# Head normalization of four tiles at a time: sums in 32-row strips, one inversion, copies through GpSimd's queue

## The chip, the cores and the metric

The kernel runs on one core of one Trainium2 chip, in one launch, in float32. The metric is device time in microseconds of that core; lower is better. A time is the median of several runs.

## The reference

Two transformer blocks are computed one after the other on 512 tokens of 1024 features (the first also on 256 context tokens). The first has two layers, each with a projection into query, key and value heads, three branches (global attention, window attention, a short convolution), gates, an output product and an expert stage (16 experts). The second has one layer with two attentions. What matters here is what happens to every query and key tile before its attention: each head of 64 features is normalized and rotated.

```python
def rmsnorm(x, g):
    x32 = x.astype(jnp.float32)
    y = x32 * lax.rsqrt(jnp.mean(x32 * x32, axis=-1, keepdims=True) + EPS)
    return (y * g.astype(jnp.float32)).astype(x.dtype)

def apply_rope(x, cos, sin):
    half = HEAD_DIM // 2
    ...
    x1, x2 = x[..., :half], x[..., half:]
    return jnp.concatenate([x1 * c - x2 * s, x2 * c + x1 * s], axis=-1)

q = rmsnorm(p_q.reshape(B, n, n_heads, HEAD_DIM), qg)
if rope is not None:
    q = apply_rope(q, *rope)
```

Context keys and queries are normalized and not rotated.

## The kernel before

Activations lie with features on the partitions and tokens on the columns. A query or key **tile** is 128 features, that is two heads, by 768 tokens (512 latent and 256 context) or by 512. Layer 0 of the first block has ten tiles of 768. Layer 1 has two key tiles of 768 and eight query tiles of 512. The second block (in the code l = 2) has thirteen tiles of 512: one key tile "ka", four "qa", four "kb", four "qb".

The order of all work is a list of jobs per layer, PLAN, written by `plan_layer` and `plan_second`; each engine walks the same list and does its own part of each job. `pipelined` (L365) lays the head jobs between the projections. Per tile:

- "qk": PE multiplies (8 steps of 128 features, L1076). ACT squares the PSUM result into `squares[n % 2]`. DVE copies the result to its place (L2396) and so frees the PSUM slot. There are three such slots, used in turn, so the projection after next but one needs this copy.
- "hs": PE sums the squares of each head with a 128x128 matrix of ones in blocks (`C_HEAD`, L1341). All 64 rows of a head then hold the same sum. ACT takes the root into `roots[n % 2]`, DVE inverts it (L2404) and multiplies the tile by gain and inverted root (L2406).
- "swap": ACT's queue issues four DMAs of 32 partitions each (L1983), which copy the tile with the two halves of each head exchanged into a turn term.
- "rot": DVE multiplies the turn term by the sines and the tile by the cosines and adds (L2416 to L2418).

Behind the tiles come the value jobs "v" (L1204), two in a layer and three in the second block. Then comes attention. A unit "S" is the scores of two heads for 128 tokens (PE L1355), copied with mask and row minimum by DVE (L2582); "E" is the exponential on ACT; "T" turns the result round on PE (L1367) and a copy by ACT (L2079) or DVE (L2606) takes it out. The two score areas of PSUM are freed by DVE, so PE cannot multiply the second unit's scores before DVE has copied the first's. The last rotation of a layer stands in the list behind the second unit.

DVE and ACT issue in order and wait on semaphores. SP's queue loads weights into a ring of six chunks of 1 MB as PE frees them. GpSimd's queue has little to do in these stages: in layer 0 it clears a sum buffer in memory with six stores of 512 KB (L1810), once the first key tile is rotated.

The buffers of the old scheme:

```python
roots = [rs, pr[:, 1, :]]
squares = [sq, pr[:, 2, :]]
...
act.dma_start(turn_terms[l][n % 2][to], t[at:at + HD // 2]).then_inc(s_swapped[n % 2], 16)
```

Of the kernel before, what the change touches and what calls it, by code (L numbers as in the profile page):

```python
# [100 lines left out]
def program(nc, x, c, ctx_in, c_ctx, w_ada, b_ada, g_mix, g_ffn, w_in, qg_a, kg_a, qg_b, kg_b, sink_b, conv_w,  # L101
            w_branch, w_out, w_router, w_e_gate, w_e_up, w_e_down, norm_gain_2, w_in_2, q_norm_a_2, k_norm_a_2,
            sinks_a_2, q_norm_b_2, k_norm_b_2, w_out_2, consts, out):
    with ExitStack() as stack:
# [58 lines left out]
        roots = [rs, pr[:, 1, :]]  # L163
        squares = [sq, pr[:, 2, :]]
        turn_terms = [[b.rearrange("p (c f) -> p c f", c=2) for b in (pr[:, 0, 0:NX], merged[:, 4 * NT:4 * NT + NX])]] * 2
        turn_terms.append([pr[:, 0, 0:NX].rearrange("p (c f) -> p c f", c=2), pr[:, 0:2, NX:NT]])
# [198 lines left out]
        def pipelined(l, jobs):  # L365

            order, sums, rots, swaps = [], [], [], []
            for j in jobs:
                order.append(j)
                if swaps:  # L370
                    order.append(("swap",) + swaps.pop(0))
                while len(rots) > 1:
                    order.append(rots.pop(0))
                if sums:
                    t = sums.pop(0)
                    order.append(("hs",) + t)
                    rots.append(("rot",) + t)
                    swaps.append(t)
                if j[0] == "qk":
                    sums.append(j[1:])  # L380
            order += [("swap",) + t for t in swaps] + rots
            for t in sums:
                order += [("hs",) + t, ("swap",) + t, ("rot",) + t]
            return order
# [63 lines left out]
        def plan_layer(l):  # L448
# [17 lines left out]
            attention, last = attention_order(l), first.pop()  # L466
            assert last == last_rot(l, 1)
            attention.insert(attention.index(("S", l, 1)) + 1, last)
# [22 lines left out]
        def event(name, keys):  # L491
            return Count(sem(name), keys)
# [22 lines left out]
        qn_ready = event("head_normed", of("hs"))  # L515
        q_ready = event("head_rotated", of("rot"))
        s_swapped = [sem(f"head_halves_swapped{n}") for n in range(2)]
        rots = of("rot")
        rot_number = {j[1:]: n for n, j in enumerate(rots)}
# [418 lines left out]

        def halves(w):
            return [(0, 512)] + ([(512, w)] if w > 512 else [])  # L940

        def qk_dest(l, name):
# [3 lines left out]
            return {"ka": k2a, "qa": q2a, "kb": k2b, "qb": q2b}[name[:2]][:, int(name[2:] or 0), :]  # L946

# [48 lines left out]
        def _(pe):  # L996
# [131 lines left out]
            def run(j):  # L1128
# [67 lines left out]
                elif kind == "v":  # L1196
# [3 lines left out]
                    n, nt = (P, 6) if l < 2 else (P, 4) if j[2] == 0 else (CH, 4)  # L1200
                    b = begin(j)
# [132 lines left out]
                elif kind == "hs":  # L1334
# [3 lines left out]
                    need(qsq_ready, ("qk",) + j[1:])  # L1338
# [5 lines left out]
                elif kind in ("swap", "rot"):  # L1344
# [421 lines left out]
        def _(pool):  # L1766
# [35 lines left out]

            load_params(pool, 1)
            pool.memset(clear, 0.0).then_inc(s_clear, 1)
            pool.dma_start(wr[:, :, :], w_router[0].rearrange("(k p) e -> p k e", p=P)).then_inc(s_router, 16)
            pool.wait_ge(s_clear, 1)
            pool.wait_ge(q_ready.sem, q_ready.at["rot", 0, "ka"])
            for t in range(NT // P):
                st, r = ("x", t * P) if t < NX // P else ("c", t * P - NX)
                pool.dma_start(sums[st][r:r + P, :], clear).then_inc(s_zeroed, 16)  # L1810
            for l in range(DEPTH):
                if l == 1:
                    pool.wait_ge(oT_ready.sem, oT_ready.at["O", 1, 2 * TILES[1] - 1])
# [27 lines left out]
                else:  # L1841
                    for i in range(1, ROUNDS):
                        pool.wait_ge(piece_full.sem, piece_full.at["in", i - 1, KD - 1])
                        fetch_rows(1, i, (0, 1))

# [38 lines left out]
        def _(act):  # L1884
# [59 lines left out]
            def run(j):  # L1944
# [19 lines left out]
                elif kind == "qk":  # L1964
                    w = width(l, j[2])
                    n = hs_number[("hs",) + j[1:]]
                    b = A.read(j)
                    if n >= 2:
                        A.read(hs_of[l][n - 2])
# [894 lines left out]
```

## Time and profile before

| | us |
|---|---|
| median of 3 runs | 3043.26 (3042.82 to 3045.39) |
| the profiled execution | 3041.93 |
| its span | 3039.8 |
| PE busy | 2926.5 (96%) |
| DVE busy | 1115.6 (37%) |
| ACT busy | 622.8 (20%) |
| GpSimd busy | 78.3 (3%) |

The span is one execution from its first to its last instruction. The chain that ended last runs through PE for 87% of it, through DMA for 7% and through DVE for 3%. The stages that the change touches are three: the projections of layer 0 from about 44 to 183 us, of layer 1 from about 1585 to 1693, and of the second block from about 2717 to 2847, each with the start of the attention behind it.

### The profile page before, as it was taken

How to read it: one execution, taken by the hardware profiler on the slowest of the kernel's cores; microseconds unless marked ns; L12 is line 12 of the kernel's file. 1: busy time of each engine (PE TensorE's matmuls, PEld its weight loads, DVE VectorE, ACT ScalarE, POOL GpSimd, SP SyncE). 2: the span in 40 equal slices, each digit the busy share in tenths (PEclk: the TensorE clock that was granted, in tenths of full speed). 3: DMA queues.
4: the chain of work that ended last, by engine and by line, in shares of the span. 5: the costliest groups of instructions: out<-in, count | busy, mean ns of one | idle time of the engine just before them, and what ended most of it. 6: DMA issues, size and time to landing. Idle time of an engine off the chain costs nothing.

```text
span 3039.8 us, 33448 instructions
## 1 busy us (share of the span) xinstructions
PE 2926.5 (96%) x13265; PEld 1464.3 (48%) x13265; DVE 1115.6 (37%) x1678; ACT 622.8 (20%) x1157; POOL 78.3 (3%) x92
## 2 busy tenths in 40 slices
PE   7999999999999999999999999999979998999999
PEld 4565655555555222222234655677433333334547
DVE  4764546566614000000147554334121110138352
ACT  3145530000002110101022453111011101021161
POOL 1000000000000001102000000000000000000000
PEclk9999999999999999999999999999989999999999
DMA  8230013443523899999971201223489999974300
GB/s 256 66 94 15 15 38 129 174 165 125 165 78 111 355 374 396 368 401 349 364 208 38 80 28 30 74 83 90 180 337 417 418 418 418 418 227 114 83 1 28
DMA packets 252321, 587.50 MB, mean 193 GB/s; under 512 B 64280, under 2 KB 143912, under 8 KB 231048
## 3 DMA queue, kind: packets, MB, share of 16 engines
q1 hardware_dynamic: 237072, 554.02, 49.4%
q0 software_dynamic: 7680, 22.62, 2.5%
q10 hardware_dynamic: 7416, 8.71, 1.2%
q8 instruction: 108, 1.77, 0.2%
q14 instruction: 45, 0.37, 0.0%
HBM read 561.44 MB, written 15.21 MB: 190 GB/s over the span
## 4 chain that ended last, share of the span: by engine, by line
PE 87%; DMA 7%; DVE 3%; issue 1%; ACT 1%; SPq 1%; ACTq 0%; DVEq 0%; POOL 0%; POOLq 0%
PE ps L1076 26%; PE ps L1527 10%; PE ps L1651 7%; PE ps L1539 5%; PE ps L1141 5%; PE ps L1096 5%; PE ps L1191 5%; PE ps L1367 3%; PE ps L1355 3%; PE ps L1401 3%; PE ps L1204 2%; PE ps L1588 2%; PE ps L1165 2%; DMA ring<-in_w_e_up 1%; DMA ring<-in_w_e_down 1%; PE ps L1341 1%
## 5 line engine op out<-in xcount | busy, mean ns | idle before, releaser
L1076 PE MATMUL ps<-hT,ring 128*128 128x512 f32 (+1 forms) x1696 | 604.5, 514 | 3.5 <-ACT hT L1889 3.4
L1076 PEld LDWEIGHTS ps<-hT,ring 128*128 128x128 f32 x1696 | 321.9, 191 | 276.0 <-issue 251.9
L1527 PE MATMUL ps<-ring,hT 128*64 128x512 f32 x992 | 235.9, 605 | 3.0 <-DMA ring<-in_w_e_up 3.0
L1141 PE MATMUL ps<-hT,ring 128*128 128x512 f32 (+1 forms) x448 | 181.5, 533 | 0.7 <-DVEq L1874 0.7
L1651 PE MATMUL ps<-ring,hT 128*64 128x512 f32 x640 | 157.6, 602 | 17.4 <-DMA ring<-in_w_e_down 10.0
L1889 ACT ACTIVATE prob<-prob,nms 128x768 f32<-128x768 f32 (+5 forms) x224 | 159.2, 711 | 14.9 <-DVE nms L2582 4.5
L1191 PE MATMUL ps<-merged,ring 128*128 128x512 f32 (+1 forms) x384 | 142.7, 526 | 3.1 <-issue 3.1
L1367 PE MATMUL ps<-con,prob 128*128 128x128 f32 x872 | 140.1, 283 | 3.5 <-DVE merged L2606 1.6
L1076 PE MATMUL ps<-obuf,ring 128*128 128x512 f32 (+1 forms) x384 | 142.1, 523 | 0.0
L1367 PEld LDWEIGHTS ps<-con,prob 128*128 128x128 f32 x872 | 96.4, 140 | 91.8 <-issue 78.8
L1889 ACT ACTIVATE prob<-ps 128x768 f32<-128x768 f32 (+2 forms) x55 | 36.7, 667 | 490.7 <-PE ps L1076 418.9
L2732 DVE TENSOR_TENSOR qbuf<-qbuf,ps 128x1536 f32<-128x1536 f32 x8 | 14.0, 1754 | 335.1 <-ACT qbuf L1889 335.1
L1527 PEld LDWEIGHTS ps<-ring,hT 128*64 128x64 f32 x992 | 63.4, 137 | 145.3 <-issue 144.5
L1539 PE MATMUL ps<-ring,hT 128*32 128x512 f32 x992 | 121.1, 598 | 0.5 <-ACT hT L1889 0.5
L2794 DVE SCALAR_TENSOR_TENSOR xT<-ps,mod,xT 128x512 f32<-128x512 f32 x40 | 30.0, 751 | 245.2 <-PE ps L1588 244.6
L2079 ACT COPY merged<-ps 128x512 f32<-128x512 f32 (+1 forms) x128 | 71.5, 559 | 169.7 <-PE ps L1367 129.8
L1191 PEld LDWEIGHTS ps<-merged,ring 128*128 128x128 f32 x384 | 71.2, 190 | 70.5 <-issue 67.4
L1651 PE MATMUL ps<-obuf,hT 128*64 128x512 f32 x232 | 99.2, 603 | 5.1 <-DMA vbuf<-in_w_e_down 3.5
L1355 PE MATMUL ps<-kbuf,obuf 64*128 64x256 f32 (+2 forms) x576 | 100.9, 464 | 3.0 <-DVEq L1874 1.0
L1076 PEld LDWEIGHTS ps<-obuf,ring 128*128 128x128 f32 x384 | 72.4, 190 | 62.8 <-issue 59.5
L2582 DVE CUSTOM_DVE_ANT_0 prob<-ps,zero 128x768 f32<-128x768 f32 (+1 forms) x80 | 68.1, 851 | 88.6 <-PE ps L1355 81.0
L1651 PEld LDWEIGHTS ps<-ring,hT 128*64 128x64 f32 x640 | 49.6, 138 | 105.1 <-issue 104.4
(368 smaller groups left out, 3675.1 us busy)
## 6 DMA issues: line engine op xcount, KB each, us to landing
ring<-in_w_e_gate SPq DMA_DIRECT2D x79, 1024.0 KB, 15.4
ring<-in_w_e_up SPq DMA_DIRECT2D x65, 1024.0 KB, 14.4
ring<-in_w_e_down SPq DMA_DIRECT2D x60, 1024.0 KB, 13.5
ring<-in_w_in SPq DMA_DIRECT2D x49, 1024.0 KB, 6.1
ring<-in_w_ada SPq DMA_DIRECT2D x48, 1024.0 KB, 6.7
merged<-in_w_e_up SPq DMA_DIRECT2D x25, 1024.0 KB, 14.8
merged<-in_w_e_down SPq DMA_DIRECT2D x19, 1024.0 KB, 12.6
merged<-in_w_e_gate SPq DMA_DIRECT2D x18, 1024.0 KB, 16.0
```

Source lines behind the costliest of these rows:

```text
L1076: mm = pe.matmul(ps[:, b + a:b + e], lhs[:, k, :], rhs[:, k, a:e], start=k == 0, stop=k == nk - 1)
L1096: mm = pe.matmul(ps[:, bank:bank + HALF], lhs[:, k, :], rhs[:, k, :], start=first and k == 0, stop=k == 3, skip_group_check=not first)
L1141: mm = pe.matmul(ps[:, BANK[SIDE]:BANK[SIDE] + hi - lo], ring3(slot)[:, k, m % 2 * P:(m % 2 + 1) * P], h3[:, k, lo:hi], start=k == 0, stop ...
L1191: mm = pe.matmul(ps[:, b:b + e - a], w[:, k, :], m3[:, k, a:e], start=k == 0, stop=k == KD - 1)
L1355: mm = pe.matmul(ps[:, b[a] + c0:b[a] + c0 + w], q[r, u["g"], u["q0"]:u["q0"] + P], k[r, u["kj"], k0:k0 + w], start=True, stop=True)
L1367: mm = pe.transpose(ps[:, o:o + P], scored(j[1], j[2], a, u)[:, m * P:(m + 1) * P], ident)
L1401: mm = pe.matmul(out_, v(tiles[m], col), exp_, start=m == 0, stop=m == len(tiles) - 1, tile_position=(0, a * HD))
L1527: mm = pe.matmul(ps[e * CX:(e + 1) * CX, b + h * 512:b + (h + 1) * 512], lhs, second_weights(slot_of[sub], e, h), start=k == 0, stop=k == ...
L1539: mm = pe.matmul(ps[q:q + CC, b + 1024:b + 1536], lhs, second_weights(slot_of[k % 2], e, h), start=k == 0, stop=k == KD - 1, tile_position ...
L1651: mm = pe.matmul(to, lhs[:, k - 1 + j, s0:s0 + CX], second_weights(own[e], j, h), start=k + j == 1, stop=k + j == KD, tile_position=(0, e ...
L1889: return sc.activation(o, i, f, **kw)
L2079: A.do(sc.copy(*turned_to(j)), tb_done[r], j)
```

## The change

Tiles are normalized four at a time, in groups that the code calls quads, in the order of their projections: four, four and two tiles in layers 0 and 1, four, four, four and one in the second block.

- Head sums: each tile's squares lie in a row of their own (`squares[0..3]`). The stationary matrix is only 32 columns wide, 16 for each head, and the four tiles write their sums into four strips of 32 partitions of one PSUM area. All rows of a head within a strip are equal.
- One root and one inversion serve the group, in two pieces: columns 0 to 512, and 512 to 768 where tiles are wide.
- "spread", on GpSimd's queue: one DMA per tile copies its strip of 32 rows of the inverted roots out to 128 rows, each row four times, into `inverse_roots`.
- "nrm", on DVE: a scaling per tile, after all copies of the group have landed.
- "swap", on GpSimd's queue: after the group's last scaling, four DMAs for each run of like tiles, with whole rows of 512 tokens. For layer 0's first group that is 12 DMAs, for its second 8, for its last 4.
- "rot": three DVE passes per tile, after all swaps of the group have landed.

The group's sums go behind the next tile's projection, its scalings behind the one after, its rotations behind the third. In layers 0 and 1 the last group's rotations are taken behind the second attention unit: two tiles, where it was one.

```diff
+        squares = [pr[:, r, :] for r in range(4)]
+        by_tile = merged[:].rearrange("p (r t) -> p r t", t=NT)
+        inverse_roots = [by_tile[:, 0:4, :]] * 2 + [obuf[:, 0:4 * NX].rearrange("p (r t) -> p r t", t=NX)]
+        turn_terms = [by_tile[:, 4:8, 0:NX]] * 2 + [obuf[:, 4 * NX:8 * NX].rearrange("p (r t) -> p r t", t=NX)]
...
         def pipelined(l, jobs):
...
+                if made % 4 == 0 or made == len(tiles):
+                    n = (made - 1) // 4
+                    quad = tiles[4 * n:made]
+                    sums = [("hs", l, n), ("spread", l, n)]
+                    normed = [("nrm",) + t for t in quad] + [("swap", l, n)]
+                    rots = [("rot",) + t for t in quad]
+                    if made == len(tiles) and l < 2:
+                        for stages in waiting:
+                            order += sum(stages, [])
+                        waiting = [[sums + normed]]
+                        late = rots
+                    else:
+                        waiting.append([sums, normed, rots])
...
-                    for a, e in halves(width(*j[1:])):
-                        mm = pe.matmul(ps[:, b + a:b + e], con[:, C_HEAD:C_HEAD + P], squares[hs_number[j] % 2][:, a:e],
-                                       start=True, stop=True)
+                    for a, e in halves(NT):
+                        for r, t in enumerate(quads[j]):
+                            if width(*t) >= e:
+                                mm = pe.matmul(ps[32 * r:32 * (r + 1), b + a:b + e], con[:, C_HEAD + HD - 16:C_HEAD + HD + 16],
+                                               squares[r][:, a:e], start=True, stop=True, tile_position=(0, 32 * r))
...
+            def spread_and_swap(quad):
+
+                l = quad[1]
+                pool.wait_ge(inverted.sem, inverted.at[quad])
+                col = NT if hs_number[quad] % 2 == 0 else 0
+                for r, t in enumerate(quads[quad]):
+                    w = width(*t)
+                    root_rows = bass.AP(sqrs, 32 * r * 2 * NT + col, [[2 * NT, 32], [0, P // 32], [1, w]])
+                    pool.dma_start(inverse_roots[l][:, r, 0:w], root_rows).then_inc(s_spread, 16)
+                pool.wait_ge(qn_ready.sem, qn_ready.at[("nrm",) + quads[quad][-1]])
+                if before_quad[quad]:
+                    pool.wait_ge(q_ready.sem, q_ready.at[("rot",) + quads[before_quad[quad]][-1]])
+                for a, e in kinds(quad):
+                    tiles = tiles_from(*quads[quad][a], e - a)
+                    for r in range(0, P, HD // 2):
+                        to, at = slice(r, r + HD // 2), r + HD // 2 if r % HD == 0 else r - HD // 2
+                        pool.dma_start(turn_terms[l][to, a:e, :], tiles[at:at + HD // 2]).then_inc(s_swapped, 16)
...
-                        act.dma_start(turn_terms[l][n % 2][to], t[at:at + HD // 2]).then_inc(s_swapped[n % 2], 16)
...
-                    V.do(v.reciprocal(root[:, 0:w], root[:, 0:w]))
+                    root, parts = roots[hs_number[j] % 2], summed(j)
+                    for r, a, e in parts:
+                        ins = v.reciprocal(root[r, a:e], root[r, a:e])
...
+                elif kind == "nrm":
+                    dve.wait_ge(s_spread, spread_at[quad_of[j[1:]]])
                     t = qk_dest(*j[1:])[:, 0:w]
-                    V.do(v.scalar_tensor_tensor(t, t, gain_col(*j[1:]), root[:, 0:w], ALU.mult, ALU.mult), qn_ready, j)
+                    V.do(v.scalar_tensor_tensor(t, t, gain_col(*j[1:]), inverse_roots[l][:, place_of[j[1:]], 0:w], ALU.mult, ALU.mult),
+                         qn_ready, j)
...
-                    dve.wait_ge(s_swapped[n % 2], 16 * (P // (HD // 2)) * (n // 2 + 1))
+                    dve.wait_ge(s_swapped, swap_at[quad_of[j[1:]]])
```

How the list moves the work is seen on DVE. Before, the last instructions of layer 0 ahead of the first scores (L2582, scores written to `prob`) are those of the tile before the last, which was rotated there, with the inversion and scaling of the last tile:

```order
L2404 RECIPROCAL prob<-prob 128x768 [waits root_ready,head_rotated]
L2406 SCALAR_TENSOR_TENSOR obuf<-obuf,pv,prob 128x768 [waits dve_step]
L2416 TENSOR_TENSOR prob<-prob,con 128x512 [waits head_halves_swapped0,head_normed]
L2417 TENSOR_TENSOR obuf<-obuf,con 128x512 [waits dve_step]
L2418 TENSOR_TENSOR obuf<-obuf,prob 128x512 [waits dve_step]
L2582 ISA prob,nms<-ps,zero 128x768 [waits psum_full0,head_rotated]
```

Now, at the same place, between the last rotation of the second group and the first scores:

```order
L2497 TENSOR_TENSOR merged<-merged,con 128x512 [waits head_halves_swapped,head_rotated]
L2498 TENSOR_TENSOR obuf<-obuf,con 128x512 [waits dve_step]
L2499 TENSOR_TENSOR obuf<-obuf,merged 128x512 [waits dve_step]
L2481 RECIPROCAL sq_rs<-sq_rs 64x512 [waits root_ready,head_rotated]
L2481 RECIPROCAL sq_rs<-sq_rs 64x256 [waits dve_step]
L2489 SCALAR_TENSOR_TENSOR obuf<-obuf,pv,merged 128x768 [waits head_roots_spread,head_roots_inverted]
L2489 SCALAR_TENSOR_TENSOR obuf<-obuf,pv,merged 128x768 [waits head_roots_spread,head_normed]
L2663 ISA prob,nms<-ps,zero 128x768 [waits psum_full0,head_normed]
```

The scaling of the last pair, with its wait for the copies (`head_roots_spread`), stands ahead of the first scores, and what it waits for starts only after the inversion just above it.

On PE, before, from the projection of layer 0's ninth tile on (L1076), each tile's sum (L1341) follows the next tile's projection:

```order
L1076 MATMUL ps<-hT,ring 128x512 x8
L1076 MATMUL ps<-hT,ring 128x256 x8
L1341 MATMUL ps<-prob,con 128x512
L1341 MATMUL ps<-prob,con 128x256
L1076 MATMUL ps<-hT,ring 128x512 x8
L1076 MATMUL ps<-hT,ring 128x256 x8
L1341 MATMUL ps<-sq_rs,con 128x512
L1341 MATMUL ps<-sq_rs,con 128x256
L1204 MATMUL ps<-ring,hT 128x128 x48
L1341 MATMUL ps<-prob,con 128x512
L1341 MATMUL ps<-prob,con 128x256
L1204 MATMUL ps<-ring,hT 128x128 x48
```

Now, from the same projection on:

```order
L1124 MATMUL ps<-hT,ring 128x512 x8
L1124 MATMUL ps<-hT,ring 128x256 x8
L1393 MATMUL ps<-prob,con 32x512 x4
L1393 MATMUL ps<-prob,con 32x256 x4
L1124 MATMUL ps<-hT,ring 128x512 x8
L1124 MATMUL ps<-hT,ring 128x256 x8
L1254 MATMUL ps<-ring,hT 128x128 x48
L1393 MATMUL ps<-prob,con 32x512 x2
L1393 MATMUL ps<-prob,con 32x256 x2
L1254 MATMUL ps<-ring,hT 128x128 x48
```

The sums of tiles five to eight stand behind the ninth projection, those of the last two between the value jobs, where the sum of the last tile stood before.

## Rows read from the trace of the kernel before

**Rows 1.** Windows, layer 0's projections: span, busy time (instructions) by engine, PE's clock, DMA share, GB/s.
```profile
76.00:152.00 76.00, 76.00 (x235) 44.38 (x234) 56.17 (x38) 11.97 (x14) 3.17 (x6) 1.00 0.21 66
```

**Rows 2.** Timeline of PE, layer 0: start us, duration us, engine, line, operation, tiles, count.
```profile
64.96 1.45 PE L1341 MATMUL ps<-sq_rs,con 128*128 128x512 f32 x4
66.25 10.48 PE L1076 MATMUL ps<-hT,ring 128*128 128x512 f32 x32
76.57 1.45 PE L1341 MATMUL ps<-prob,con 128*128 128x512 f32 x4
...
159.13 10.88 PE L1204 MATMUL ps<-ring,hT 128*128 128x128 f32 x96
169.85 1.46 PE L1341 MATMUL ps<-prob,con 128*128 128x512 f32 x4
```

**Rows 3.** Timeline of PE, second block's projections.
```profile
2732.61 1.02 PE L1341 MATMUL ps<-prob,con 128*128 128x512 f32 x2
2733.47 7.31 PE L1204 MATMUL ps<-ring,hT 128*128 128x128 f32 x64
2741.15 1.10 PE L1341 MATMUL ps<-sq_rs,con 128*128 128x512 f32 x2 [0.37 <-ACTq L1874]
...
2833.14 13.98 PE L1204 MATMUL ps<-ring,hT 128*128 128x256 f32 x64
```

**Rows 4.** DVE's groups in layer 1's projections: shapes, count, busy us, mean ns, idle before.
```profile
L2404 DVE RECIPROCAL sq_rs<-sq_rs 128x512 f32<-128x512 f32 x4 | 13.4, 3354 | 1.3 <-ACT sq_rs L1889 1.2
...
L2404 DVE RECIPROCAL sq_rs<-sq_rs 128x768 f32<-128x768 f32 x1 | 5.0, 4953 | 0.2 <-ACT sq_rs L1889 0.2
...
L2417 DVE TENSOR_TENSOR obuf<-obuf,con 128x512 f32<-128x512 f32 x7 | 4.8, 692 | 0.2
...
L2406 DVE SCALAR_TENSOR_TENSOR obuf<-obuf,pv,prob 128x512 f32<-128x512 f32 x4 | 3.0, 752 | 0.1
...
L2406 DVE SCALAR_TENSOR_TENSOR kbuf<-kbuf,pv,prob 128x768 f32<-128x768 f32 x1 | 1.0, 1018 | 0.0
```

**Rows 5.** Timeline of DVE, start of layer 0's attention.
```profile
184.73 0.96 DVE L2582 CUSTOM_DVE_ANT_0 prob<-ps,zero 128x768 f32<-128x768 f32 x1 [1.97 <-PE ps L1355]
...
191.40 0.69 DVE L2416 TENSOR_TENSOR merged<-merged,con 128x512 f32<-128x512 f32 x1 [0.67 <-DMA merged<-obuf]
...
193.58 0.69 DVE L2606 COPY merged<-ps 128x512 f32<-128x512 f32 x1
```

**Rows 6.** Timelines of PE and DVE, layer 1: its first head sum, and DVE's first scores.
```profile
1599.82 1.02 PE L1341 MATMUL ps<-sq_rs,con 128*128 128x512 f32 x2
...
1695.36 0.96 DVE L2582 CUSTOM_DVE_ANT_0 prob<-ps,zero 128x768 f32<-128x768 f32 x1 [3.57 <-PE ps L1355]
```

**Rows 7.** Timeline of PE, start of layer 0's attention: second unit's scores, a turn.
```profile
187.05 1.56 PE L1355 MATMUL ps<-kbuf,obuf 64*128 64x512 f32 x8 [0.53 <-DVEq L1874]
...
194.42 0.63 PE L1367 MATMUL ps<-con,prob 128*128 128x128 f32 x4 [0.68 <-DVE merged L2606]
```

**Rows 8.** Timeline of PE, experts of layer 0: matmuls into strips of 32 rows.
```profile
1104.36 1.92 PE L1539 MATMUL ps<-ring,hT 128*32 128x512 f32 x16
```

**Rows 9.** GpSimd's six stores: issue ns min/median/max, start us; then time to landing.
```profile
L1810 POOL DMA_DIRECT2D expert_sums_x<-qbuf x4: 532/534/557, 93.2 to 94.8; - x4
...
DMA to landing us min/median/max: 3.0/5.2/7.3
```

**Rows 10.** Landing of ACT's swaps: from 76 to 170 us, then the last four.
```profile
DMA to landing us min/median/max: 1.9/2.0/3.7
...
DMA to landing us min/median/max: 6.3/6.4/6.6
```

**Rows 11.** Windows: in the stores, around one tile's swaps, and the ring's refill.
```profile
95.00:100.00 5.00, 5.00 (x21) 3.80 (x20) 3.74 (x2) 0.01 (x1) 1.39 (x3) 1.00 0.99 379
160.00:165.00 5.00, 5.00 (x47) 5.00 (x46) 4.65 (x4) 0.90 (x1) 0.00 (x0) 1.00 0.23 56
183.00:200.00 17.00, 15.33 (x74) 8.32 (x75) 9.96 (x18) 9.98 (x18) 0.00 (x0) 1.00 1.02 324
```

More of the change, by code:

```diff
@@ L365, in pipelined @@
         def pipelined(l, jobs):
-            order, sums, rots, swaps = [], [], [], []
+            tiles = [j[1:] for j in jobs if j[0] == "qk"]
+            order, waiting, made = [], [], 0
             for j in jobs:
                 order.append(j)
[L370 to L384, printed above, removed]
+                for stages in waiting:
+                    order += stages.pop(0)
+                waiting = [stages for stages in waiting if stages]
+                if j[0] != "qk":
+                    continue
+                made += 1
+                if made % 4 == 0 or made == len(tiles):
[5 more added lines that the diff above has]
+                    if made == len(tiles) and l < 2:
+                        for stages in waiting:
+                            order += sum(stages, [])
[3 more added lines that the diff above has]
+                        waiting.append([sums, normed, rots])
+            assert not waiting
+            return order + late if l < 2 else order
         SHORT = ("rb", "rr", "lg")
@@ L514, in program, with kinds @@
         qsq_ready = event("head_square_ready", of("qk"))
[L515 removed]
+        inverted = event("head_roots_inverted", of("hs"))
+        qn_ready = event("head_normed", of("nrm"))
         q_ready = event("head_rotated", of("rot"))
[L517 to L519 removed]
+        s_spread = sem("head_roots_spread")
+        s_swapped = sem("head_halves_swapped")
+        quads, quad_of, place_of = {}, {}, {}
+        for n in range(3):
+            tiles = [j[1:] for j in PLAN[n] if j[0] == "qk"]
+            for at, t in enumerate(tiles):
+                quad_of[t], place_of[t] = ("hs", n, at // 4), at % 4
+                quads.setdefault(("hs", n, at // 4), []).append(t)
+        def kinds(quad):
+            out = []
+            for r, t in enumerate(quads[quad]):
+                if out and t[1][:-1] == quads[quad][r - 1][1][:-1] and t[1][-1].isdigit():
+                    out[-1][1] = r + 1
+                else:
+                    out.append([r, r + 1])
+            return out
+        swap_at, spread_at, before_quad = {}, {}, {}
+        swaps, spreads, quad_before = 0, 0, None
+        for j in of("hs"):
+            before_quad[j], quad_before = quad_before, j
+            swaps += len(kinds(j)) * P // (HD // 2) * 16
+            spreads += len(quads[j]) * 16
+            swap_at[j], spread_at[j] = swaps, spreads
         v_ready = event("values_ready", of("v"))
@@ L937, in width, with summed @@
             return NT if l == 0 or (l == 1 and name in ("ka", "kb")) else NX
+        def summed(quad):
+            wide = [r for r, t in enumerate(quads[quad]) if width(*t) == NT]
+            return [(slice(0, 32 * len(quads[quad])), 0, NX)] + ([(slice(32 * wide[0], 32 * (wide[-1] + 1)), NX, NT)] if wide else [])
         def halves(w):
```

83 lines of the change are left out of this document (50 added, 33 removed).

## The prediction

> **What bounds the kernel now.** I read the windows first: from 76 to 152 us, the projections of layer 0, PE is busy all the time at the full granted clock (1.00, the level of 2.4 GHz), DVE for 56 of 76 us, the DMA engines a fifth of it [rows 1]. So an instruction taken from PE in a projection is worth its own time, as long as nothing later comes late. Then PE's timeline: in layer 0 a projection of 768 tokens takes 10.3 us (from 66.25 to 76.57) and the head sum ahead of it 1.29 (from 64.96) [rows 2]. A sum of 512 tokens takes 0.86 (2732.61 to 2733.47) [rows 3], and a projection of 512 then two thirds of the wide one, 6.88. Then DVE's side: a reciprocal takes 4.95 us for 768 columns and 3.35 for 512, the scaling 1.02 or 0.75, one rotation three passes of 0.69 [rows 4]. In layers 0 and 1 DVE waits 1.97 and 3.57 us for the first scores, which it takes at 184.73 and 1695.36 [rows 5, 6]. The second pair of scores can be multiplied only when DVE has emptied the banks of the first: PE waits for DVE at 187.05 and for DVE's copy at 194.42 [rows 7]. From DVE's first scores on, a late DVE is a late PE.
>
> **What it takes from PE.** 33 head sums are now made: 12 wide ones (1.29) and 21 narrow ones (0.86), 33.5 us. Instead there are ten groups, whose matmuls write 32 output rows each, side by side. Whether four of these run at once is shown by the experts' 128*32 matmuls: 16 records of 512 columns in 1.92 us, the tail of the last included [rows 8]; a matmul is two records, as the four of a wide head sum show (rows 2: 1.45 us for two matmuls), so four of them take some 0.95 and not 3.4. A group costs 1.4 wide and 0.95 narrow, 11 us in all. PE's own gain is 22 us: 8.7 in layer 0, 6.0 in layer 1, 7.4 in the second block.
>
> **What it puts on the path.** Now DVE scales a tile only after its inverted root was copied out by GpSimd's queue, and rotates only after all tiles of the group were scaled and their halves copied. DVE works in order, so both waits stand in front of everything behind them. Both are hidden while PE projects the next tiles; behind the last group of a layer there are only the two value jobs, 10.7 us each [rows 2].
>
> The prices of the copies have no row of their own. On this queue six stores of 512 KB, 0.53 apart, landed 3.0 us after the issue for the first and 7.3 for the last [rows 9]: 3.0 for one and 1.4 for each further 512 KB. By that four copies of 384 KB (layer 0) take 5.8 us, four of 256 KB 4.4. That is the low end. The copies read only 32 partitions; the only transfers that do so are the swaps, which moved 56 GB/s at a share of 0.23, or 243 GB/s at a full share, against 379 of the stores [rows 11]: 1.57 MB and 1.05 MB at that pace, with 1.6 us around them (3.0 less 1.4), are 8.1 and 5.9 us. I take the middle, 7.0 and 5.2, since the copies' pieces of 2 or 3 KB lie between the swaps' 1 KB and the stores' 4. The eight swaps of a group pay 7 x 0.53 for issue [rows 9] and 2.3 to land (2.0 is the median of today's, of half the bytes [rows 10]), 6.0; twelve where key tiles come singly, 8.1. Then there is the company: when SP refills the ring after the value jobs, the DMA engines are full for 17 us [rows 11], and a 64 KB swap took 6.4 us instead of 2.0 [rows 10]. So a copy in that stretch pays 4.4 more, and one that meets the single chunk after the first value job 1.5 (my choice between nothing and the 1.7 by which one swap of the quiet stretch was late, 3.7 against 2.0).
>
> Ports bear on these copies too. The Trainium skill (SBUF — State Buffer, Door 1: The DMA port swizzle) says that a transfer on partitions 0 to 31 uses half of the DMA ports, with 189 GB/s measured for 1 MiB; as an estimate by it, four copies of 384 KB take some 8.3 us instead of 7.0. No row here has such a copy.
>
> **Layer 0.** The second group is summed behind the ninth tile. That tile's product ends at 64.96 + 7 x 10.32 + 1.4 = 138.6, the sums at 140.0; square and root take 2.2, the reciprocal in two pieces 5.1: 147.3. Copies 7.0, four scalings 4.2, swaps 6.0 + 1.5, four rotations 8.7: 174.7. Only now the roots of the last two tiles are inverted, 5.1; their two copies (3.7 by the low rule, 0.6 over it, and 3.7 of the ring's 4.4, since its refill is half over by then) 8.0, two scalings 2.1: DVE takes its first scores at about 189.8, where it took them at 184.73: 5.0 late. PE itself is through the value jobs at 173.1 and stands some 14 us. Then two rotations stand in front of the copy at 193.58 [rows 5] instead of one: 2.2 more, of which a wait of 0.67 is filled. Layer 0: **+6.5**, the 8.7 included.
>
> **Layer 1.** Here a group of four takes DVE longer than PE. Two tiles are done where today's first sum stands (1599.82 [rows 6]); two wide ones, a narrow one and the first group's sums bring 1599.8 + 2 x 10.32 + 6.88 + 1.4 = 1628.7; roots 2.2, reciprocals 5.1, copies 6.0 (two of them wide), scalings 3.7, twelve swaps 8.1, rotations 8.7: 1662.5. Two bank copies 1.5, reciprocal 3.4, copies 5.2, scalings 3.2, swaps 7.5, rotations 8.7: 1692.0. The last pair: 3.4, copies 7.0 (3.0 and 4.0 for the ring), scalings 1.6: 1704.0, against 1695.36 [rows 6]: 8.6 late, and 1.5 for the second rotation. Layer 1: **+10.1**.
>
> **Second block.** The groups cost DVE and the queue some 30 us for PE's 28.4, but a bank comes free some 4 us before PE needs it again, and behind the last group lie a value job and four gate projections, from 2833.14 on [rows 3]. I leave the loss at nothing; if this cover is gone, PE waits for a bank by what the group is longer, 2 to 5 us. The gain is 7.4 and the waits around the old sums (the first value job and its wait of 0.37 fill 7.68 us, from 2733.47 to 2741.15, where a product of as many columns takes 6.88 [rows 3]; 0.4 more at the others, an estimate). Second block: **-8.6**.
>
> Nothing else costs: ACT loses 132 swap issues, none of them on PE's path; the last four of a layer ran beside DVE's first scores. The stores of zeros move behind 12 swaps, from 93 to about 130, and the convolution that waits for them comes far in the attention. The stages between are bound by PE or by weights whose loads follow PE's progress, so a delay goes through.
>
> **Sum:** 6.5 + 10.1 - 8.6 = +8.0. The profiled execution took 3041.93 (span 3039.8), so 3049.9; the median of the runs is 1.3 above it, well within what I can tell. I say **3050**. Below 0.2%, 6 us, a difference is not told from none.
>
> **Rivals.**
> 1. *The copies land at their unloaded price.* Copies 5.8 and 4.4, no company on the rings. Layer 0: 1.2 + 1.5 + 4.3 less, -0.5. Layer 1: 0.9 + 0.8 + 1.5 + 4.0 less, +2.9. With -8.6: 3041.9 - 6.2 = 3035.7 with everything free; with half of it about 3043. It decides at 8 us of copy time less than my sum: from there on the kernel is not slower. For it: groups earlier in a projection meet empty rings. Against it: the swap of 6.4 us stands exactly where the last pair's copies will [rows 10]. Chance 0.27.
> 2. *Copies from 32 partitions run at half the pace*, because a source of 32 partitions feeds only a part of the engines' pace. Against the low rule that adds 4.2 us for four wide copies and 2.8 for four narrow ones, where I have put 1.2 and 0.8: over the five on the path +10, so about 3060. For it: the 243 GB/s, itself no limit that the row proves. Against it: the swaps had four pieces of 1 KB where a copy has one of 2 or 3. The rule on ports in the paragraph above is the skill's form of this rival. Chance 0.13.
> 3. *All of PE's gain shows.* If copies and swaps together cost under 8 us from the eighth tile on in layer 0 instead of 22, DVE is ready at 175 when PE is: 3041.9 - 22 + 3 for the rotations, 3023. Against it: the issue of eight swaps alone takes 4 us, and no landing is under 1.9 [rows 9, 10]. Chance 0.05.
> 4. *It doesn't do what it says:* the four matmuls run one after another, 0.86 each. PE gains nothing, layers 0 and 1 keep DVE's chain a few us later, the second block loses its 7.4: about 3060. Rows 8 speak against it. Chance 0.03.
>
> **How the numbers follow.** My case has 0.52; its own spread, a few us on each of seven copies, is 3042 to 3058, of which 0.12 lies within 6 us of before. Rival 1 gives 0.09 to faster and 0.18 to the same, rival 2 and 4 0.16 to slower, rival 3 0.05 to faster: faster 0.14, same 0.30, slower 0.56. The range takes in rival 1 nearly whole and rival 2 at half: 3036 to 3062.
>
> **What would show it.** In the new profile: groups of head sums with eight records of 512 columns in about 0.95 us, PE's busy time some 20 us less; PE idle 12 to 16 us in front of the second pair of scores in layers 0 and 1, ended by DVE, and DVE in turn waiting for DMA in front of the scaling; the first scores on DVE some 14 us (layer 0) after PE has made them; in the second block PE without gaps and 8 us shorter. I am wrong if DVE's wait for the last pair's copies is 3 us and not 7, if four copies land in under 5 us in layer 0, or if PE waits in the second block.

## The result, and the profile after

The changed kernel took 3068.97 us (median of 4 runs, 3067.39 to 3070.51) against 3044.32 for the kernel before: a ratio of 1.0081, interval 1.0064 to 1.0099. I had said 3050 and at most 3062. Its profiled execution took 3068.83 us, with a span of 3066.9, 27.1 over the old span.

Where the 27 us arose is read from the starts of a few instructions that stand in both kernels. In the kernel before, the timeline of PE has these: the first turn of denominators in layer 0's attention, the first projection of layer 1, the first turn in its attention, the first projection of the second block, and the first turn in its attention.

```profile
214.26 0.60 PE L1373 MATMUL ps<-con,sq_rs 128*128 128x128 f32 x4
...
1585.55 0.70 PE L1076 MATMUL ps<-hT,ring 128*128 128x512 f32 x1 [0.72 <-ACT hT L1889]
...
1724.82 0.60 PE L1373 MATMUL ps<-con,sq_rs 128*128 128x128 f32 x4
...
2717.55 7.03 PE L1076 MATMUL ps<-merged,ring 128*128 128x512 f32 x16
...
2897.12 0.60 PE L1373 MATMUL ps<-con,sq_rs 128*128 128x128 f32 x4
```

The same five in the changed kernel:

```profile
228.05 0.60 PE L1425 MATMUL ps<-con,sq_rs 128*128 128x128 f32 x4
...
1604.39 0.70 PE L1124 MATMUL ps<-hT,ring 128*128 128x512 f32 x1 [0.72 <-ACT hT L1966]
...
1759.58 0.60 PE L1425 MATMUL ps<-con,sq_rs 128*128 128x128 f32 x4
...
2752.60 13.90 PE L1124 MATMUL ps<-merged,ring 128*128 128x512 f32 x32
...
2924.31 0.60 PE L1425 MATMUL ps<-con,sq_rs 128*128 128x128 f32 x4
```

They are late by 13.8, 18.8, 34.8, 35.1 and 27.2 us. So layer 0's front (its projections and the start of its attention) costs 13.8, the rest of the layer, with its experts, 5.0, layer 1's front 15.9, and the second block gives back 7.9. This subtraction is used for every run below.

Timeline of PE in the changed kernel, end of layer 0's projections (the last pair's sums, the second value job, the scores of the first two units, each with a side product behind it):

```profile
160.23 1.48 PE L1393 MATMUL ps<-prob,con 128*32 128x512 f32 x8
161.64 10.98 PE L1254 MATMUL ps<-ring,hT 128*128 128x128 f32 x96
174.73 2.14 PE L1407 MATMUL ps<-kbuf,obuf 64*128 64x512 f32 x8 [2.10 <-DVE obuf L2499]
176.79 3.05 PE L1189 MATMUL ps<-hT,ring 128*128 128x512 f32 x4
196.38 2.93 PE L1407 MATMUL ps<-kbuf,obuf 64*128 64x512 f32 x8 [16.53 <-DVEq L1951]
...
207.65 2.91 PE L1189 MATMUL ps<-hT,ring 128*128 128x512 f32 x4
```

PE stands for 16.5 us in front of the second unit's scores, and the same eight records then take 2.93 us instead of 1.56 [rows 7]. The bracket names DVE. What DVE did is in its timeline:

```profile
98.38 5.14 DVE L2481 RECIPROCAL sq_rs<-sq_rs 128x512 f32<-128x512 f32 x2 [0.20 <-ACT sq_rs L1966]
...
114.84 2.07 DVE L2489 SCALAR_TENSOR_TENSOR kbuf<-kbuf,pv,merged 128x768 f32<-128x768 f32 x2 [6.23 <-DMA merged<-sq_rs]
...
128.35 0.69 DVE L2497 TENSOR_TENSOR merged<-merged,con 128x512 f32<-128x512 f32 x1 [8.34 <-DMA merged<-obuf]
...
141.28 5.14 DVE L2481 RECIPROCAL sq_rs<-sq_rs 128x512 f32<-128x512 f32 x2 [0.20 <-ACT sq_rs L1966]
...
157.37 4.18 DVE L2489 SCALAR_TENSOR_TENSOR obuf<-obuf,pv,merged 128x768 f32<-128x768 f32 x4 [5.86 <-DMA merged<-sq_rs]
...
170.35 0.69 DVE L2497 TENSOR_TENSOR merged<-merged,con 128x512 f32<-128x512 f32 x1 [8.79 <-DMA merged<-obuf]
...
179.06 5.12 DVE L2481 RECIPROCAL sq_rs<-sq_rs 64x512 f32<-64x512 f32 x2
...
191.95 2.07 DVE L2489 SCALAR_TENSOR_TENSOR obuf<-obuf,pv,merged 128x768 f32<-128x768 f32 x2 [7.76 <-DMA merged<-sq_rs]
...
194.06 0.96 DVE L2663 CUSTOM_DVE_ANT_0 prob<-ps,zero 128x768 f32<-128x768 f32 x1
...
205.93 0.69 DVE L2687 COPY merged<-ps 128x512 f32<-128x512 f32 x1
```

GpSimd's timeline has the issues that belong to these waits:

```profile
104.14 2.17 POOL L1863 DMA_DIRECT2D merged<-sq_rs  x4 [89.53 <-DVE sq_rs L2481]
...
146.72 2.19 POOL L1863 DMA_DIRECT2D merged<-sq_rs  x4 [12.69 <-DVE sq_rs L2481]
```

From the first issue to the scaling, a group's four copies take 10.7 us, both times, where I had 7.0 (and the issue itself comes 0.6 and 0.3 us after the end of the inversion). DVE waits idle five times for DMA before its first scores, the last three times for 5.9, 8.8 and 7.8 us. The first scores come at 194.06 instead of 184.73 [rows 5]; the first copy that PE waits for comes at 205.93 instead of 193.58.

Windows of the changed kernel (span, busy time by engine, clock, DMA share, GB/s): inside the first group's copies, and over PE's stall.

```profile
107.00:110.00 3.00, 3.00 (x9) 1.33 (x8) 0.96 (x1) 0.52 (x1) 0.00 (x0) 1.00 0.95 195
```
```profile
180.00:196.00 16.00, 0.00 (x0) 0.00 (x0) 7.95 (x7) 0.94 (x2) 2.81 (x6) 0.58 0.77 256
```

The DMA engines are busy for 95% and move half of what the stores moved at 99% [rows 11]: the packets themselves are slow. And over the stretch in which PE idles its granted clock is 0.58, so it falls to the lower level (1.2 GHz).

In layer 1 DVE shows the same chain, shorter by the narrow tiles:

```profile
1664.12 1.54 DVE L2489 SCALAR_TENSOR_TENSOR obuf<-obuf,pv,merged 128x512 f32<-128x512 f32 x2 [7.84 <-DMA merged<-sq_rs]
...
1697.43 3.12 DVE L2489 SCALAR_TENSOR_TENSOR obuf<-obuf,pv,merged 128x512 f32<-128x512 f32 x4 [7.38 <-DMA merged<-sq_rs]
...
1708.19 0.69 DVE L2497 TENSOR_TENSOR merged<-merged,con 128x512 f32<-128x512 f32 x1 [7.65 <-DMA merged<-obuf]
...
1725.46 1.54 DVE L2489 SCALAR_TENSOR_TENSOR obuf<-obuf,pv,merged 128x512 f32<-128x512 f32 x2 [5.21 <-DMA merged<-sq_rs]
```

PE waits here for DVE 1.6 us in front of the first value job, 4.6 in front of the first pair of scores and 10.5 in front of the second. In the second block PE has no gap from 2752.6 to 2874.5. As a whole PE is busy for 2918.3 us, only 8 less than before.

### The profile page after: what moved, and what is told of

Same layout as the page of the kernel before. It is cut to its first block, busy times and chain, and to the rows that moved or that the text cites. A ratio compares the mean times of both kernels' runs of the same rounds, so it can differ in the third digit from the quotient of the medians.

```text
span 3066.9 us, 33322 instructions
## 1 busy us (share of the span) xinstructions
PE 2918.3 (95%) x13265; PEld 1451.4 (47%) x13265; DVE 1026.3 (33%) x1659; ACT 607.0 (20%) x1138; POOL 135.8 (4%) x201
## 4 chain that ended last, share of the span: by engine, by line
PE 80%; DMA 10%; DVE 6%; issue 1%; POOL 1%; ACT 1%; SPq 1%; DVEq 0%; ACTq 0%; POOLq 0%
PE ps L1124 23%; PE ps L1579 10%; PE ps L1703 7%; PE ps L1189 5%; PE ps L1591 5%; PE ps L1144 5%; PE ps L1239 5%; PE ps L1407 4%; PE ps L1419 3%; PE ps L1453 3%; PE ps L1640 2%; PE ps L1213 2%; DMA ring<-in_w_e_up 1%; DMA merged<-sq_rs 1%; DMA ring<-in_w_e_down 1%
## 5 line engine op out<-in xcount | busy, mean ns | idle before, releaser
L1124 PEld LDWEIGHTS ps<-hT,ring 128*128 128x128 f32 x1696 | 321.2, 191 | 276.7 <-issue 251.1
L1966 ACT ACTIVATE prob<-ps 128x768 f32<-128x768 f32 (+2 forms) x70 | 47.0, 671 | 636.2 <-PE ps L1124 499.5
L1189 PEld LDWEIGHTS ps<-hT,ring 128*128 128x128 f32 x448 | 79.7, 195 | 45.5 <-issue 42.6
```

Source lines behind the costliest of these rows:

```text
L1124: mm = pe.matmul(ps[:, b + a:b + e], lhs[:, k, :], rhs[:, k, a:e], start=k == 0, stop=k == nk - 1)
L1189: mm = pe.matmul(ps[:, BANK[SIDE]:BANK[SIDE] + hi - lo], ring3(slot)[:, k, m % 2 * P:(m % 2 + 1) * P], h3[:, k, lo:hi], start=k == 0, stop ...
L1966: return sc.activation(o, i, f, **kw)
```

## The experiments

The columns after the median are the steps of lateness against the kernel before in the profiled execution, as above: layer 0's front, layer 0's rest, layer 1's front, second block. Each ratio is to the kernel before as it ran beside that run, with medians from 3042.1 to 3044.3 us.

| run | us | ratio to before (interval) | l0 | rest | l1 | block 2 |
|---|---|---|---|---|---|---|
| changed kernel | 3068.97 | 1.0081 (1.0064 to 1.0099) | 13.8 | 5.0 | 15.9 | -7.9 |
| e1 no copies | 3044.21 | 1.0004 (0.9994 to 1.0014) | 4.2 | 1.2 | 3.3 | -8.4 |
| e2 source of 128 rows | 3061.48 | 1.0059 (1.0042 to 1.0076) | 13.8 | 4.1 | 12.3 | -8.4 |
| e3 two queues | 3071.03 | 1.0096 (1.0079 to 1.0112) | 14.5 | 2.4 | 15.5 | -6.6 |
| e4 filler | 3068.26 | 1.0087 (1.0071 to 1.0104) | 10.6 | 4.4 | 16.8 | -8.1 |
| e5 halves | 3067.01 | 1.0079 (1.0059 to 1.0099) | 16.5 | 1.7 | 14.1 | -6.6 |
| e6 exchange from ScalarE | 3093.68 | 1.0167 (1.0146 to 1.0187) | 22.0 | 5.5 | 24.0 | 2.8 |
| e7 early inversion | 3050.68 | 1.0025 (1.0015 to 1.0035) | 3.7 | 1.5 | 9.9 | -6.6 |
| e8 second block only | 3035.76 | 0.9975 (0.9965 to 0.9984) | -2.5 | 4.3 | 0.3 | -7.1 |
| e9 spaced rows | 3063.22 | 1.0067 (1.0047 to 1.0087) | 14.1 | 1.9 | 13.8 | -7.9 |
| e10 64 rows | 3066.98 | 1.0080 (1.0059 to 1.0100) | 12.4 | 3.7 | 14.7 | -5.8 |
| e11 later turns | 3044.50 | 1.0010 (1.0000 to 1.0020) | 4.8 | 0.7 | 8.0 | -7.4 |
| e12 the same, 128 rows | 3036.54 | 0.9984 (0.9974 to 0.9993) | -1.2 | 0.4 | 2.4 | -8.4 |

The column "rest", where no version differs in its work, ran from 0.4 to 5.5. That much a single execution owes to other things; e8, untouched in layer 0, is 2.5 early there. In e4, 2.8 us came between layer 1's front and the second block, which no column holds. Part of the column "l0" is there before any copy is issued, too: DVE's copy ahead of the first group's inversion starts at 97.22 in the changed kernel, at 95.52 in e4 and at 99.17 in e6. Differences of 2 us in one stage are not read.

**e1, no copies.** Edit:

```diff
-                    pool.dma_start(inverse_roots[l][:, r, 0:w], root_rows).then_inc(s_spread, 16)
-                    dve.wait_ge(s_spread, spread_at[quad_of[j[1:]]])
+                    V.need(inverted, quad_of[j[1:]])
```

> The copies out of the 32-row strips are left out: the scaling reads the inverted roots where they lie, so each tile is scaled with rows of other tiles. Everything else, the swaps and their queue included, stands. Theory (the copies cost layers 0 and 1 what the new trace shows: 10.7 and 7.5 us on the path in layer 0, 9.0, 7.8 and 4.9 in layer 1): PE has no long wait in front of the second pair of scores, layer 0 and 1 come out some 5 us each under the kernel before, the second block stays 8 us shorter; about 3027. Rival (the swaps in GpSimd's queue and the two late rotations are the larger part): PE still waits over 8 us there, 3050 or more.

Both were off. Without the copies the median is 24.8 us lower (23.4 by the ratios), which is all of the loss. But the kernel is no faster than before: PE still waits 6.9 us in layer 0, with the inversion of the last pair still behind the rotations, and then multiplies the scores at the lower clock.

```profile
183.13 2.93 PE L1407 MATMUL ps<-kbuf,obuf 64*128 64x512 f32 x8 [6.93 <-DVEq L1947]
```

**e2, source of 128 rows; e9, spaced rows; e10, 64 rows.** The line that names the source became, in turn:

```diff
-                    root_rows = bass.AP(sqrs, 32 * r * 2 * NT + col, [[2 * NT, 32], [0, P // 32], [1, w]])
+                    root_rows = bass.AP(sqrs, col, [[2 * NT, P], [1, w]])
...
+                    root_rows = bass.AP(sqrs, r * 2 * NT + col, [[4 * 2 * NT, 32], [0, P // 32], [1, w]])
...
+                    root_rows = bass.AP(sqrs, 64 * (r // 2) * 2 * NT + col, [[2 * NT, 64], [0, 2], [1, w]])
```

> Each copy reads the first w columns of all 128 rows of the root buffer instead of 32 rows four times: as many DMAs, as many bytes, the same queue and waits, other data (tiles are scaled with rows of other tiles). Theory (a source of 32 partitions is what makes the copies slow): four copies of 384 KB come down from 10.7 us to 6 or 7 between the first issue and the scaling, the kernel to some 3053. Rival (the bytes, the queue or the number of DMAs set the price): 10 us or more as now, 3069.

> Each copy still reads 32 partitions and each row four times, but every fourth partition of the buffer (0, 4, ... 124 and so on) instead of 32 in a row; so tiles are scaled with rows of other tiles. Bytes, DMAs, queue and waits are as in the changed kernel. Theory (the way out of the buffer is shared by neighbouring partitions, and 32 in a row reach only half of the ways): four copies of 384 KB in layer 0 take some 6 us from the first issue to the scaling, as with a source of 128 partitions. Rival (reading each row four times is what costs): 10 to 11 us.

> Each copy reads 64 partitions in a row, 0 to 63 or 64 to 127, and each row twice; tiles are scaled with rows of other tiles. Theory (neighbouring partitions share the way; by the rule on ports 64 in a row reach no more ways than 32): 10 to 11 us for the four copies in layer 0. Rival (the number of times a row is read, or the number of source partitions as such, sets the pace): about 8 us, halfway.

DVE's timeline of e2, the first scaling of layer 0 (copies issued from 105.29), the second group's first rotation (exchange issued from 158.21) and the last pair's scaling (issued from 183.21):

```profile
111.16 2.07 DVE L2489 SCALAR_TENSOR_TENSOR kbuf<-kbuf,pv,merged 128x768 f32<-128x768 f32 x2 [1.41 <-DMA merged<-sq_rs]
...
169.09 0.69 DVE L2497 TENSOR_TENSOR merged<-merged,con 128x512 f32<-128x512 f32 x1 [11.17 <-DMA merged<-obuf]
...
191.72 2.07 DVE L2489 SCALAR_TENSOR_TENSOR obuf<-obuf,pv,merged 128x768 f32<-128x768 f32 x2 [8.81 <-DMA merged<-sq_rs]
```

And e9: GpSimd's issue and DVE's scaling, then the window inside the copies.

```profile
105.00 2.17 POOL L1863 DMA_DIRECT2D merged<-sq_rs  x4 [90.41 <-DVE sq_rs L2481]
```
```profile
110.88 2.07 DVE L2489 SCALAR_TENSOR_TENSOR kbuf<-kbuf,pv,merged 128x768 f32<-128x768 f32 x2 [1.39 <-DMA merged<-sq_rs]
```
```profile
107.00:110.00 3.00, 3.00 (x10) 1.51 (x9) 0.96 (x1) 0.81 (x1) 0.16 (x1) 1.00 0.93 354
```

The four copies take 5.9 us in e2 and 5.9 in e9, against 10.7: it isn't the number of 32 rows nor the fourfold reading, but where the rows lie: 32 side by side are slow, 32 spaced over all partitions are as fast as 128. In e10, 64 neighbours with each row read twice, they take 9.3 (103.53 to 112.83). That is between the two expectations, nearer to the theory's. The Trainium skill (SBUF — State Buffer, Door 1: The DMA port swizzle) says that 32 neighbouring partitions reach half of the ports and 64 no more. By that rule e9 is fast and e10 slow, and the traces agree (5.9 and 9.3 us), with some gain from 64 rows read twice over 32 read four times (9.3 for 10.7). The page's 189 GB/s is also near the 195 of the window; my estimate of 8.3 us by it had left out what lies around a transfer.

e2 shows the other half of the story too. In layer 0 the fast copies gain next to nothing. The second group's exchange is issued 3.6 us sooner (158.21 for 161.85) and ends only 1.3 sooner (169.09 for 170.35). SP issues a chunk of 1 MB at 160.3 in the changed kernel and at 161.5 in e2, so it is under way in both; that it holds the exchange back is argued from these times, no run takes it away. And the last pair's copies, in the ring's refill, take 8.5 us with the fast source, where they took 7.5 with the slow one; from 184 to 188 us the DMA engines are full in both (shares of 1.11 and 1.08).

**e3, two queues, and e5, halves.** Every second copy, or those of the upper two strips, from ScalarE's queue:

```diff
+                elif kind == "spread":
+                    A.need(inverted, quad)
+                    spread_out(act, quad, 1, s_spread_b)
```

> Every second copy of a group goes from ScalarE's queue, as soon as the roots are inverted, so that two strips are read at a time and the issues stand side by side; the result is the same. Theory (each copy is held by its own 32 source partitions, other strips would be free): the group's copies land in 6 to 7 us, 3055; some of it may be lost where ScalarE, waiting for the inversion, squares the next tile late. Rival (the DMA engines are full of these packets anyway): 9 to 10 us for the four, 3066 to 3070.

> As the run on two queues, but GpSimd's queue copies the strips in partitions 0 to 63 and ScalarE's those in 64 to 127 (there it was every other strip); the result is the same. Theory (a source in 32 or 64 partitions of one half uses only part of the way into the buffer, and the two halves have a way of their own): strips of both halves are read at once and the four copies of layer 0 land in 6 to 7 us after the first issue, like those with a source of 128 partitions; kernel 3061 to 3065. Rival (what is slow is that each row is read four times, wherever it lies): 9 to 10 us as before, 3068 to 3071.

ScalarE's and DVE's timelines of e3, then of e5: the first issue, which is ScalarE's, and the scaling.

```profile
104.33 1.31 ACTq L1003 DMA_DIRECT2D merged<-sq_rs  x2
114.45 2.07 DVE L2500 SCALAR_TENSOR_TENSOR kbuf<-kbuf,pv,merged 128x768 f32<-128x768 f32 x2 [5.06 <-DMA merged<-sq_rs]
```
```profile
104.27 1.30 ACTq L1004 DMA_DIRECT2D merged<-sq_rs  x2
114.82 2.07 DVE L2501 SCALAR_TENSOR_TENSOR kbuf<-kbuf,pv,merged 128x768 f32<-128x768 f32 x2 [5.49 <-DMA merged<-sq_rs]
```

The four copies took 10.1 and 10.6 us, and the second group's 11.2 and 11.1. A second queue helps little or not at all, and neither does reading both halves of the buffer from two queues, against my expectation. The rival of e3 fits: from 107 to 110 us the DMA engines are full in both runs (shares of 1.03 and 1.02) and move 221 and 235 GB/s. The rival of e5, the fourfold reading, is refuted by e9. Why packets from both halves together go no faster stays open.

**e4, filler.**

```diff
+                    if l < 2 and j[2] == 1:
+                        pe.wait_ge(free[2], used[2])
+                        keep_clock(BANK[2], (17, 10)[l])
```

> PE gets 17 (layer 0) and 10 (layer 1) matmuls of 512 columns into a free bank in front of the second pair of scores, where it stood 16.5 and 10.5 us; nothing else changes. Theory (a part of the loss is the clock that fell during the stall): the granted clock stays 1.00, the second pair of scores takes 1.56 us instead of 2.93 and the side product behind it 1.9 instead of 2.9, and the kernel gains 2 to 3 us per layer: 3064. Rival (DVE sets the end of this stretch, so a slow PE costs nothing): 3069.

PE's timeline of e4: the second value job, the filler, the second unit's scores, and the side product behind the copy that PE waits for.

```profile
159.94 10.98 PE L1254 MATMUL ps<-ring,hT 128*128 128x128 f32 x96
...
176.34 14.76 PE L1058 MATMUL ps<-con 128*128 128x512 f32 x34
194.54 1.56 PE L1410 MATMUL ps<-kbuf,obuf 64*128 64x512 f32 x8 [3.45 <-DVEq L1954]
...
204.44 2.91 PE L1189 MATMUL ps<-hT,ring 128*128 128x512 f32 x4
...
1735.58 3.52 PE L1189 MATMUL ps<-hT,ring 128*128 128x512 f32 x4
```

The last line is from layer 1; in the changed kernel the same product took 1.88 us:

```profile
1740.22 1.88 PE L1189 MATMUL ps<-hT,ring 128*128 128x512 f32 x4
```

The scores are back at 1.56 us. The column has layer 0 better by 3.2, but 1.7 of that is there before the filler (the second value job starts at 159.94 instead of 161.64). From DVE's first scores to the first turn of denominators the kernel before needs 29.5 us, the changed kernel 34.0 and e4 32.6: the filler gives back 1.4, just what the scores are shorter. The side product behind the copy, for which PE waits 2.8 us again, takes 2.91 as without filler. Layer 1 gains nothing (32.9 for 32.5): the scores take 1.56 there too and DVE's copy comes 1.4 sooner after the first scores, but then the side product runs at the lower clock, 3.52 for 1.88. The total isn't told from the changed kernel, as the rival had it. So a fallen clock is a cost of the stall, 1.4 us at each layer's second scores, and the filler's gain is lost where the clock falls again.

**e6, exchange from ScalarE's queue.** The exchange's DMAs are taken from `spread_and_swap` and issued in ScalarE's job "swap".

> The exchange of halves goes back to ScalarE's queue, four to twelve DMAs at a time as in the changed kernel; the copies stay with GpSimd. Theory (what a group's exchange costs is its eight or twelve issues of 0.55 us and the landing of the last, on any queue, and GpSimd was free): it takes 7 to 9 us as now, ScalarE stands behind its wait and squares late, and the kernel is as slow or slower, 3069 to 3080. Rival (GpSimd's queue makes it slow): under 6 us, 3060 or less.

The second group's exchange takes 8.6 us (163.69 to 172.26), as from GpSimd, so the queue isn't what makes it slow. ScalarE stands with work behind it: in its timeline the copy of a value job out of PSUM follows 27.4 us of idle time, and PE waits 25.2 us for ScalarE before the first scores:

```profile
196.23 2.54 ACTq L2068 DMA_DIRECT2D merged<-obuf  x4
198.82 0.80 ACT L2072 COPY vbuf<-ps 128x768 f32<-128x768 f32 x1 [27.35 <-issue]
```
```profile
199.81 2.93 PE L1407 MATMUL ps<-kbuf,obuf 64*128 64x512 f32 x8 [25.23 <-ACTq L1943]
```

With the jobs in this order, the move of the exchange to GpSimd's queue was needed. The run came out worse than either expectation.

**e7, early inversion; e11, later turns; e12, with the wide source.** The order of three stages in the list, and the place of the last rotations:

```diff
-                        for stages in waiting:
-                            order += sum(stages, [])
-                        waiting = [[sums + normed]]
+                        waiting = [[sums + sum(sum(waiting, []), []) + normed]]
...
-            at = attention.index(("S", l, 1)) + 1
+            at = attention.index(("S", l, 2)) + 1
```

> One step of DVE's list is moved: in layers 0 and 1 the last pair's roots are inverted, and its copies issued, in front of the rotations of the group before instead of behind them. Nothing is left out. Theory (the loss is a chain: inversion and copies of the last pair stand in a row behind eight rotations' worth of work while DVE idles 8 us just before): DVE inverts while it waits for the exchange, the copies run beside the rotations, the first scores come some 12 us earlier in layer 0 and 8 in layer 1; 3050. Rival (the rings are full there and the copies come late whatever the order): the wait for the copies moves but stays, a gain under 6 us, over 3063.

> The run with the early inversion, and in layers 0 and 1 the last pair's rotations stand behind the third attention unit instead of the second. Nothing is left out. Theory (after the early inversion the rest of the loss in these layers is the late exchange of the last pair: DVE waits 2.3 us for it and rotates 4.3 us in front of the first copy that PE waits for): 2 to 4 us a layer come back, 3044 to 3047. Rival (DVE's work is only put off and the loss with it): no more than 1 us, 3050.

> As the run before it, with the source of 128 partitions for the copies (tiles are scaled with rows of other tiles). It asks whether groups of four could pay in layers 0 and 1 if copies cost no more than my low rule. Theory (in layer 0 the copies are hidden once the inversion is early, in layer 1 a group of four is DVE's bound and faster copies show): 3 to 4 us under the run before it, 3041 to 3044, still over the 3035 of groups in the second block alone. Rival (the copies' price was all of it): under 3036.

DVE's timeline of e7:

```profile
163.54 5.12 DVE L2479 RECIPROCAL sq_rs<-sq_rs 64x512 f32<-64x512 f32 x2 [1.75 <-ACT sq_rs L1964]
...
170.85 0.69 DVE L2495 TENSOR_TENSOR merged<-merged,con 128x512 f32<-128x512 f32 x1 [2.19 <-DMA merged<-obuf]
...
179.57 2.07 DVE L2487 SCALAR_TENSOR_TENSOR obuf<-obuf,pv,merged 128x768 f32<-128x768 f32 x2
```

The inversion fills the wait for the exchange (2.19 us left of 8.79), the copies land during the rotations, and the last scaling waits for nothing. Moving one item of DVE's list gives back 18 of the 25 us by the medians, 17 by the ratios. e11 is 6 lower in the median (4.6 by the ratios), with runs from 3040.9 to 3053.5; the number is the theory's, but of its 2 to 4 us a layer the profiled executions show 2 in layer 1 and none in layer 0. e12 ends at 3036.5, under the kernel before: here my theory was too cautious and the rival nearly right. Fast copies alone gave 7.5 us (e2), next to none of it in layer 0; after the two moves they gave 8.0 (e12 against e11), and now layer 0 has its part (6.0 between the two profiled executions, of which 1.3 is there before the first copy, and 5.6 in layer 1).

**e8, second block only.** Layers 0 and 1 keep the old jobs (`if l < 2` in each engine's branches), the list of the second block is the new one.

> Layers 0 and 1 are as in the kernel before, tile by tile; only the second block sums, inverts, copies out and exchanges in groups of four. Nothing is left out. Theory (the second block's gain, 7.9 us in the trace, is its own: 13 sums less beside work that covers DVE): 3034 to 3036, the best of all. Rival (the second block gained since it came 35 us late and found all its weights there): PE waits for weights, gain under 4 us, 3038 or more.

3035.76: faster than both kernels, by 0.25% (0.16 to 0.35) against the one before, with nothing left out. The gain is the second block's own.

## Why the prediction was wrong

- **What bounds it, and PE's gain: right.** A wide group's sums take 1.50 us with the tail of the last, a narrow one's 1.06, and the projections of layer 0 and of the second block have no gap. PE stands 16.5 and 10.5 us in front of the second scores, where I said 12 to 16. But only 8 of the 20 us by which I expected PE's busy time to fall are seen; some of the rest went to matmuls at half clock, as in the rows above.
- **The price of the copies: the step that failed.** I took the middle of 5.8 and 8.1 us and 7.0; it was 10.7, beyond my upper bound. For layer 1's and the second block's groups I said 6.0 and 5.2 and got 9.0 and 7.6 to 8.9. My upper bound took 243 GB/s from the swaps; the window shows 195 at a share of 0.95, which by the same rule makes 9.7; the last 1.0 stays open. Rival 2, to which I gave 0.13, named the cause and came to 10.0, and e9 against the changed kernel shows it; its 3060 for the kernel lacked, like my 3050, the term behind the first scores and the 5.0 outside the change. The error was to average two rows where one of them (the swaps) had the feature in question, 32 neighbouring partitions.
- **The exchange: nearly right.** In layer 0 9.0 and 8.5 us where I had 8.1 and 7.5, in layer 1 7.5 and 7.4 for 8.1 and 7.5.
- **The last pair's copies: near in layer 0, too dear in layer 1.** 7.5 for 8.0, 4.9 for 7.0. In layer 0 their source doesn't set them, as e2 shows (8.5 with a fast source), and the DMA engines are full there. That the ring's refill sets them is argued, no run takes it away.
- **The first scores.** Late by 9.3 in layer 0 (I said 5.0) and by 12.8 in layer 1 (1727.04 against 1695.36, less the 18.8 of before; I said 8.6). About 4 more each, the copies' error: in layer 0 4.0 at the second group, with 1.3 of its exchange and a start 0.9 sooner than I had; in layer 1 3.2 and 2.9 at the two groups, less 1.8 at the last pair (all from the end of the inversion).
- **Behind the first scores: a term that was missing.** I added 1.5 for the second rotation. In layer 0 it went from 9.3 to 13.8, in layer 1 from 12.8 to 15.9. So 3.0 and 1.6 are over, and I had put them at nothing: I had forecast the idle time of PE and priced only its length. In both layers the second scores took 2.93 us instead of 1.56, which is 1.4 of it (e4 shows it in layer 0); in layer 0 the side product behind the next wait took 2.91 instead of 1.88 and the turn ahead of it 1.09 instead of 0.63, which is the rest.
- **Second block: right.** -7.9 for -8.6, no gap in PE's projections, and e8 has it by itself.
- **Outside the change** 5.0 us came in layer 0's rest, where no instruction differs. PE is busy there for 1356.3 us instead of 1352.3, with the same matmuls, and waits some 1 us longer for expert weights (6.6 for 5.5). No run ties this to the change: e8, which leaves layer 0 as it was, has 4.3 of it, e11 and e12 have 0.7 and 0.4.
- Layer 0 was thus 7.3 worse than said, layer 1 5.8, the rest 5.0, the second block 0.7: 18.8 in all. The profiled execution was 26.9 longer than the old one, 18.9 over my 8.0.

## What to carry to other kernels

When a transfer is added, price it by the row that shares its partitions, not by its size; a copy out of few neighbouring rows ran at half pace here. In a list that an engine walks in order, put what starts a transfer ahead of the work that can cover it: one such move was worth some 17 us, about twice the second block's gain. Here batching paid where much work lay behind the last group, and lost where the next stage waited for that group.

## What the runs showed of the hardware

- Between 107 and 110 us, copies from 32 neighbouring partitions ran at 195 GB/s with the DMA engines at a share of 0.95, from 64 neighbours at 246 (e10), from every fourth partition at 354 (e9), from 128 at 367 (e2).
- Two queues were together little faster than one: 221 GB/s with two strips of the same half of the buffer at a time (e3), 235 with one of each half (e5), at a share of 1.03 and 1.02.
- After 16.5 us of idle time PE's next eight records took 2.93 us, at the level of 1.2 GHz (granted clock 0.50 from 186 to 190 us and from 196.4 to 199.2); after filler at a granted clock of 1.00 they took 1.56.
